# A hybrid decoder step: the LRU's convolution, its history and the SiLU of the GLA gate between the steps of the GLA heads

### Which function is being tuned?

```python
def _causal_dwconv(x, buf, w, b):            # width 4 for the LRU
    K, T = w.shape[0], x.shape[1]
    xe = jnp.concatenate([buf.astype(x.dtype), x], axis=1)
    y = xe[:, 0:T] * w[0] + b
    for k in range(1, K):
        y = y + xe[:, k:k + T] * w[k]
    return y, xe[:, T:]
...
    o, S_gla = _gla(q, k, v, log_a.reshape(B, T, H_GLA, DK_GLA), S_gla)
    o_gla = _head_rmsnorm(o, gla_norm_g) * jax.nn.silu(g_gate.astype(f32))
    xc, buf_lru = _causal_dwconv(l_x, buf_lru, lru_conv_w, lru_conv_b)
    h, h_lru = _rglru(xc, h_lru, lru_w_a, lru_b_a, lru_w_x, lru_b_x, lru_lambda)
    o_lru = h * jax.nn.gelu(l_gate.astype(f32))
...
    mixed = jnp.concatenate([o_gla, o_lru, o_ret], axis=-1).astype(hn.dtype)
    return mixed @ w_out, ...
```

### What was edited?

The convolution's first reader, `lcv` (the turned history), is a job of head 1; the convolution's six blocks run on VectorE in heads 2 and 3, one behind each of the levels 1, 3 and 5; the history that goes out (`lco0`, `lco1`) is turned and stored in head 2; ScalarE fills `XE` in head 1, and takes the gate's SiLU in head 3. Granules that stood behind `lcv` and `lco0` stand behind `bc0` and `gate0_0`. Buffers are moved so that they live long enough, and `CY` has one buffer in place of two.

```diff
@@ mixer_jobs
+        jobs += {1: ["lcv"], 2: ["lco0", "lco1"]}.get(h, [])
         jobs += [f"kt{h}", f"kv{h}_0", f"o{h}_0", f"o{h}_1", f"kv{h}_1"] + [f"kvs{h}_{i}" for i in range(4)]
-    jobs += ["hs", "lcv"] + [f"bc{j}" for j in range(6)] + ["lco0", "lco1"]
+    jobs += ["hs"] + [f"bc{j}" for j in range(6)]
@@ positions
-    many = {"lev0_0": 1, "hs": 2, "lcv": 1, "bc0": 3, "lco0": 2, "gate0_0": 2, "rvt0": 4, "rvt1": 2, "rvt2": 2, "lho0": 7,
+    many = {"lev0_0": 1, "hs": 2, "bc0": 4, "gate0_0": 4, "rvt0": 4, "rvt1": 2, "rvt2": 2, "lho0": 7,
@@ ScalarE: gla
                         his_to(POS[l, f"lev{h}_{k - 1}"] - LAG)
+                        if h == 1 and k == 3:
+                            drain()
+                            A(XE[:, :, 3:259], Z[:, 20:26, SP], ACT.Copy)
+                            A(XE[:, :, 259:347].rearrange("p j (b k) -> p j b k", k=11)[:, :, :, 3:11],
+                              Z[:, 20:26, SS].rearrange("p j (b k) -> p j b k", k=TS), ACT.Copy)
+                            signal(xe_ready)
...
                     if h + 1 < H:
                         gla_decay(l, h + 1, 0)
+                    else:
+                        A(Z[:, 14:20, :], Z[:, 14:20, :], ACT.Silu).then_inc(gates_ready, 1)
                     his_to(POS[l, f"lev{h}_6"] - LAG)
+                    if h == 2:
+                        take("lco0", l, OLC[:, 0:512], (0, 512), slice(0, 27)).then_inc(freed("lco0", l), 1)
+                        take("lco1", l, OLC[:, 512:768], (0, 256), slice(0, 27)).then_inc(freed("lco1", l), 1)
+                        signal(lru_rows)
@@ VectorE: gla
+                        if h >= 2 and k in (1, 3, 5):
+                            conv(3 * (h - 2) + k // 2)
+                    if h == 3:
+                        signal(xc_ready)
...
                     signal(att_ready)
+                    if h == 1:
+                        conv_state()
@@ VectorE: lru
-                V.memset(XE[:, :, 0:3], 0.0)
                 head_sums(0, "hs", l, DV)
-                b = job("lcv", l)[:, 0:192].rearrange("p (j c) -> p j c", j=6)
-                V.tensor_copy(xs[:, :, :, 0:3], b[:, :, 0:24].rearrange("p j (b k) -> p j b k", k=3))
-                V.tensor_copy(H0[:], b[:, :, 24:32]).then_inc(freed("lcv", l), 1)
-                drain()
-                dve.wait_ge(xe_ready, l + 1)
-                V.tensor_copy(LCO[:, :, 0:3], XE[:, :, 256:259])
-                V.tensor_copy(LCO[:, :, 3:27].rearrange("p j (b k) -> p j b k", k=3), xs[:, :, :, 8:11])
-                signal(lco_ready)
                 head_root(0, l)
-                conv(0)
-                conv(1)
-                conv(2)
-                signal(xc_ready)
                 head_scale(l, "bc", C_GN, 8, 14, 6, l * 3 + 1)
-                conv(3)
                 dve.wait_ge(mix_hi, l * 3 + 1)
                 dve.wait_ge(state_out, l * 256 + 128)
                 V.tensor_tensor(ML[:, 0:6, :], Z[:, 8:14, :], MHf[:, 0:6, :], ALU.subtract).then_inc(mix_ready, 1)
-                conv(4)
-                conv(5)
-                signal(xc_ready)
```

More of the change, by code:

```diff
@@ L245, in build @@
         RS = new("RS", [P, T], f32)
-        TMP = new("TMP", [P, 2, T], f32)
         TMP2 = new("TMP2", [P, 2, 64], f32)
@@ L251, in build @@
         C8 = new("C8", [P, 3, 6], f32)
+        H0 = new("H0", [P, 6, 8], f32)
         assert spot[0] <= nc.sbuf_usable_end, (spot[0], nc.sbuf_usable_end)
@@ L286, in build @@
         OSQ = at("OSQ", [P, 6, T], f32, m_at + 9216)
-        CY = at("CY", [P, 2, 344], f32, m_at + 16896)
+        GLR = at("GLR", [RANK, T], f32, m_at + 9216)
+        HR = [at("HRG", [H, 2, T], f32, m_at + 16896), at("HRR", [H, 2, T], f32, z_at + 26 * BLK)]
         GW = [at("GWA", [P, 6, 192], f32, m_at + 28160), at("GWX", [P, 6, 192], f32, m_at + 32768)]
-        OLC = at("OLC", [27, W3], f32, m_at + 37888)
+        OLC = at("OLC", [27, W3], f32, z_at + 28 * BLK)
         RVT = [at("RVT0", [P, WR], f32, m_at + 15360), at("RVT1", [P, WR], f32, m_at + 17408),
                at("RVT2", [64, WR], f32, m_at + 35840)]
-        XE = at("XE", [P, 6, 347], f32, z_at)
+        XE = at("XE", [P, 6, 347], f32, z_at + 40 * BLK)
+        CY = at("CY", [P, 344], f32, z_at + 40 * BLK + 8352)
+        LCO = at("LCO", [P, 6, 27], f32, z_at + 26 * BLK)
         AA = at("AA", [P, 6, T], f32, z_at)
-        H0 = at("H0", [P, 6, 8], f32, z_at + 7 * BLK)
         U0 = at("U0", [P, 6, 8], f32, z_at + 7 * BLK + 192)
-        LCO = at("LCO", [P, 6, 27], f32, z_at + 7 * BLK + 384)
         LHO = at("LHO", [P, 6, 9], f32, z_at + 7 * BLK + 1056)
@@ L525, in _ @@
                         gla_load(h)
+                    if h == 2:
+                        hold(lru_rows, l * 2 + 1)
+                        pool.dma_start(O["lconv_p"][l].rearrange("b k w -> (b k) w"), OLC[0:3, :]).then_inc(lru_out, 16)
+                        pool.dma_start(O["lconv_s"][l].rearrange("b k w -> (b k) w"), OLC[3:27, :]).then_inc(lru_out, 16)
                     hold(state_new, l * 8 + h + 1)
@@ L540, in _ @@
                                        src[:, hh, i0:i0 + n, :].rearrange("q i j -> i q j")).then_inc(lru_in, 16)
-                hold(lru_rows, l * 2 + 1)
-                pool.dma_start(O["lconv_p"][l].rearrange("b k w -> (b k) w"), OLC[0:3, :]).then_inc(lru_out, 16)
-                pool.dma_start(O["lconv_s"][l].rearrange("b k w -> (b k) w"), OLC[3:27, :]).then_inc(lru_out, 16)
                 hold(split_used, PANEL["z", l, 46].end)
@@ L612, in evict @@
                 elif p.kind == "glr":
-                    A(TMP[0:RANK, 0, :], src[0:RANK, 0, 0:T], ACT.Copy).then_inc(free, 1)
+                    A(GLR[:], src[0:RANK, 0, 0:T], ACT.Copy).then_inc(free, 1)
                 elif p.kind == "z":
@@ L616, in evict @@
                         act.wait_ge(job_done, job_value("lcv", p.l))
+                        act.wait_ge(lru_out, 64 * p.l + 32)
                     A(Z[:, p.i:p.i + 2, :], src[:, :, 0:T], ACT.Copy).then_inc(free, 1)
@@ L729, in lru @@
                 A(OSQ[:], Z[:, 8:14, :], ACT.Square).then_inc(osq_ready, 1)
[L730 to L733, removed]
                 his_to(POS[l, "hs"] - LAG)
                 act.wait_ge(hms_ready, l * 2 + 1)
-                A(TMP[0:H, 1, :], TMP[0:H, 1, :], ACT.Sqrt).then_inc(hrms_ready, 1)
-                A(Z[:, 14:20, :], Z[:, 14:20, :], ACT.Silu).then_inc(gates_ready, 1)
+                A(HR[0][:, 1, :], HR[0][:, 1, :], ACT.Sqrt).then_inc(hrms_ready, 1)
                 his_to(POS[l, "bc5"] - LAG)
@@ L741, in lru @@
                 act.wait_ge(mix_ready, l * 3 + 1)
[L742 to L745, removed]
                 for j in range(6):
@@ L797, in ret @@
                 act.wait_ge(hms_ready, l * 2 + 2)
-                A(TMP[0:H, 1, :], TMP[0:H, 1, :], ACT.Sqrt).then_inc(hrms_ready, 1)
+                A(HR[1][:, 1, :], HR[1][:, 1, :], ACT.Sqrt).then_inc(hrms_ready, 1)
                 his_to(POS[l, "rbc0"])
@@ L1052, in new_state, with conv_state, conv @@
                     signal(state_new)
+                xs = XE[:, :, 259:347].rearrange("p j (b k) -> p j b k", k=11)
+                def conv_state():
+                    b = job("lcv", l)[:, 0:192].rearrange("p (j c) -> p j c", j=6)
+                    V.memset(XE[:, :, 0:3], 0.0)
+                    V.tensor_copy(xs[:, :, :, 0:3], b[:, :, 0:24].rearrange("p j (b k) -> p j b k", k=3))
+                    V.tensor_copy(H0[:], b[:, :, 24:32]).then_inc(freed("lcv", l), 1)
+                    drain()
+                    dve.wait_ge(xe_ready, l + 1)
+                    V.tensor_copy(LCO[:, :, 0:3], XE[:, :, 256:259])
+                    V.tensor_copy(LCO[:, :, 3:27].rearrange("p j (b k) -> p j b k", k=3), xs[:, :, :, 8:11])
+                    signal(lco_ready)
+                def conv(j):
+                    w = [PAR[:, C_CW + 6 * k + j:C_CW + 6 * k + j + 1] for k in range(4)]
+                    V.tensor_scalar(CY[:], XE[:, j, 0:344], w[0], PAR[:, C_CB + j:C_CB + j + 1], ALU.mult, ALU.add)
+                    drain()
+                    for k in (1, 2):
+                        V.scalar_tensor_tensor(CY[:], XE[:, j, k:k + 344], w[k], CY[:], ALU.mult, ALU.add)
+                        drain()
+                    V.scalar_tensor_tensor(XC[:, j, SP], XE[:, j, 3:259], w[3], CY[:, SP], ALU.mult, ALU.add)
+                    V.scalar_tensor_tensor(XC[:, j, SS].rearrange("p (b k) -> p b k", k=TS), xs[:, j, :, 3:11], w[3],
+                                           CY[:, 256:344].rearrange("p (b k) -> p b k", k=11)[:, :, 3:11], ALU.mult, ALU.add)
+                    drain()
                 dve.wait_ge(masks_ready, l + 1)
@@ L1089, in head_sums @@
                 b = job(name, l)
-                V.tensor_scalar(TMP[0:H, 1, :], b[0:H, 0:T], 1.0 / width, EPS, ALU.mult, ALU.add).then_inc(freed(name, l), 1)
+                V.tensor_scalar(HR[n][:, 1, :], b[0:H, 0:T], 1.0 / width, EPS, ALU.mult, ALU.add).then_inc(freed(name, l), 1)
```

(41 more changed lines are left out.)

### What does the profiler show before the change?

The page is one execution under the profiler, slowest core; times in us unless marked ns, Lnnn a source line. Parts: engine busy times, 40 slices in busy tenths (PEclk is TensorE's granted clock), DMA queues, the critical chain, the costliest instruction groups (busy, mean ns, idle before and its releaser), DMA issues.

```text
span 3685.4 us, 58409 instructions
## 1 busy us (share of the span) xinstructions
PE 3470.7 (94%) x24056; PEld 3149.5 (85%) x24056; DVE 1927.1 (52%) x3745; ACT 1396.0 (38%) x2432; POOL 97.5 (3%) x159
## 2 busy tenths in 40 slices
PE   5899998898999999999999999898889999999998
PEld 1678876687888888888888999877889999999997
DVE  1344443556655445544554555537576646664664
ACT  0333332423433233333333544334254434443443
POOL 1000010001000000000000000100000000000000
PEclk7899998998999999999999999999999999999999
DMA  9676665743677667777775444434334454444443
GB/s 321 220 216 209 200 206 165 239 150 92 217 221 230 219 223 222 224 228 223 224 222 161 113 124 121 115 91 150 107 114 149 149 153 147 153 149 149 150 141 106
DMA packets 484122, 646.40 MB, mean 175 GB/s; under 512 B 25742, under 2 KB 427514, under 8 KB 483528
## 3 DMA queue, kind: packets, MB, share of 16 engines
q1 hardware_dynamic: 473472, 608.51, 52.7%
q0 software_dynamic: 10384, 34.16, 3.3%
HBM read 628.09 MB, written 14.49 MB: 174 GB/s over the span
## 4 chain that ended last, share of the span: by engine, by line
PE 85%; DMA 5%; DVE 4%; ACT 2%; issue 2%; DVEq 1%; ACTq 0%; POOL 0%; SPq 0%; POOLq 0%
PE PS L1310 83%; DMA RAW<-in_w_ada 2%; PE PS L1314 2%; DMA RAW<-in_w_in 1%; DVE WLO L886 1%; DMA RAW<-in_ffn_w_up 1%; PE PS L1327 1%; ACT WHI L601 1%; DVEq L877 1%; DMA RAW<-in_ffn_w_down 1%; DVE CY L1116 0%; DMA RAW<-in_w_out 0%; DVEq L900 0%; DVE TMP L1095 0%; DVEq L880 0%
## 5 line engine op out<-in xcount | busy, mean ns | idle before, releaser
L886 DVE TENSOR_TENSOR WLO<-RAW,WHI 128x512 fp32r<-128x512 f32 x1584 | 1044.0, 689 | 1217.6 <-ACT WHI L601 1201.7
L601 ACT ACTIVATE WHI<-RAW 128x512 fp32r<-128x512 f32 x1584 | 955.5, 627 | 1619.9 <-PE PS L1310 787.7
L1310 PE MATMUL PS<-HH,WHI 128*128 128x320 f32 (+1 forms) x4384 | 1405.4, 321 | 89.7 <-DVE WLO L886 55.9
L1310 PE MATMUL PS<-HL,WHI 128*128 128x320 f32 (+1 forms) x4384 | 1371.4, 313 | 0.0
L1310 PE MATMUL PS<-HH,WLO 128*128 128x320 f32 (+1 forms) x4384 | 1370.6, 313 | 0.0
L1310 PEld LDWEIGHTS PS<-HH,WHI 128*128 128x128 f32 (+1 forms) x4384 | 832.4, 190 | 187.4 <-issue 120.5
L1310 PEld LDWEIGHTS PS<-HL,WHI 128*128 128x128 f32 (+1 forms) x4384 | 833.0, 190 | 0.0
L1310 PEld LDWEIGHTS PS<-HH,WLO 128*128 128x128 f32 (+1 forms) x4384 | 831.7, 190 | 0.0
L1310 PE MATMUL PS<-MH,WHI 128*128 128x320 f32 x1920 | 616.0, 321 | 46.4 <-DVEq L900 27.0
L1310 PE MATMUL PS<-ML,WHI 128*128 128x320 f32 x1920 | 601.1, 313 | 0.0
L1310 PE MATMUL PS<-MH,WLO 128*128 128x320 f32 x1920 | 600.7, 313 | 0.0
(11 more groups left out here) (266 smaller groups left out, 1762.7 us busy)
## 6 DMA issues: line engine op xcount, KB each, us to landing
RAW<-in_w_ada SPq DMA_DIRECT2D x384, 512.0 KB, 4.5
RAW<-in_ffn_w_up SPq DMA_DIRECT2D x352, 512.0 KB, 3.6
RAW<-in_ffn_w_down SPq DMA_DIRECT2D x176, 512.0 KB, 3.8
RAW<-in_w_in SPq DMA_DIRECT2D x160, 512.0 KB, 3.9
RAW<-in_w_out SPq DMA_DIRECT2D x64, 512.0 KB, 3.7
RAW<-in_w_in SPq DMA_DIRECT2D x32, 384.0 KB, 4.1
ST<-in_state_gla POOLq DMA_DIRECT2D x8, 576.0 KB, 7.7
out_gla_s<-ST POOLq DMA_DIRECT2D x8, 576.0 KB, 4.2
```

Source lines behind the costliest of these rows:

```text
L601: A(WHI[:, g % 4], RAW[:, u % 4, c % 4:c % 4 + 2, :], ACT.Copy).then_inc(hi_ready, 1)
L886: V.tensor_tensor(WLO[:, g % 4], RAW[:, u % 4, c % 4:c % 4 + 2, :], WHI[:, g % 4].bitcast(f32), ALU.subtract).then_inc(split_ready, 1)
L1310: return nc.tensor.matmul(out, w, x, start=start, stop=stop)
```

### What were the times without the change?

| | |
|---|---|
| time, median of 3 (lowest, highest) | 3692.32 us (3686.79, 3693.62) |
| the profiled execution: time, span | 3687.15 us, 3685.4 us |
| TensorE busy, mean granted clock | 3470.7 us (94%), 0.962 |
| VectorE busy, ScalarE busy | 1927.1 us (52%), 1396.0 us (38%) |
| chain of work that ended last | TensorE 85%, DMA 5%, VectorE 4%, ScalarE 2% |
| SiLU of the GLA gate in layer 1 (ScalarE) | 1.81 us, behind a table load of 1.28 us |
| copies into `XE` in layer 1 (ScalarE) | 1.47 and 0.53 us |
| one split in layer 1: `WHI`, `WLO` | 0.63 us, 0.69 us |

### What was predicted before the run?

TensorE was taken to set the time, waiting on VectorE's splits behind the last GLA head. Gains of 13 to 14 us less 5 us give 8 to 9 us a layer, 17 us for both: 3675 us, range 3661 to 3690 us.

### Faster or slower?

The edit saved 0.8% of the run time.

| | before | after |
|---|---|---|
| time, median (lowest, highest), 4 runs each | 3689.56 us (3685.53, 3693.62) | 3661.39 us (3658.12, 3664.67) |
| ratio, 95% interval | | 0.992 [0.9903, 0.9937] |
| span of the profiled execution | 3685.4 us | 3656.3 us |
| TensorE busy, mean granted clock | 3470.7 us, 0.962 | 3459.1 us, 0.970 |
| VectorE busy, ScalarE busy | 1927.1 us, 1396.0 us | 1928.9 us, 1398.9 us |

The change takes 28.2 us off. VectorE and ScalarE do the same work as before; TensorE waits less, and its matmuls are in flight for 11.6 us less. In the kernel after, L1316 is the helper of the matmuls, L892 `WLO`, L603 `WHI`, L1075 to L1081 the convolution.

The account below looks back on a forecast made before the run.

Parts of the forecast that it names:

- What bounds the stretch: Behind the last GLA head TensorE waits for low halves of splits, 17.0 and 14.7 us, because VectorE runs convolution blocks first.
- The waits, 11 us a layer: Behind the last GLA head: the first wait nearly vanishes, about 7 us; of the second about 4 us go.
- the second wait: TensorE's later wait behind the last GLA head: 4 us stay for the gate product, MH and ML chain, about 4 go.
- TensorE's shorter busy time: Behind the last GLA head the granted clock, 0.70 in the first window, recovers in part: 2 to 4 us more a layer.
- The price, 3 to 7 us a layer: In heads 2 and 3 the moved blocks bring VectorE close to full; with head 3's SiLU this costs 3 to 7 us.
- Up to 1 us at each of six blocks: In heads 2 and 3 VectorE's chain of pick, difference and product may run out of its lead by this much.
- The other side, 3702 us: Blocks and SiLU with table load delay heads by full length, some 18 us a layer against 13 saved; slower: chance 0.06.

### Why was the prediction wrong?

It foresaw 17 us of gain, 3675 us, and 28 us were measured, 3661.39 us. The direction and the main cause held; the term of the sum for TensorE's busy time was far too small. "The stretch" below is the part of a layer behind the last GLA head, from the start of `OSQ` (the squares for the head sums) to the eviction of the LRU's first gate.

- **What bounds the stretch: right, and the main cause.** It said that behind the last GLA head TensorE waits for the low halves of the splits, because VectorE runs convolution blocks ahead of them. With only the six blocks put back behind the last head the changed kernel took 3683.03 us, 0.9994 of the kernel before [0.9983, 1.0005], where the whole change gave 0.992. TensorE's wait in the stretch went from 3.8 and 3.2 us (layers 0 and 1) to 16.3 and 16.6 us. The move of the blocks is the main cause of the gain.
- **The waits, 11 us a layer: near.** They fell by 10.9 us in layer 0 and 13.8 us in layer 1. About 4 us of the second wait were to stay, for the chain of the gate's product, `MH` and `ML`; 3.2 us stayed in layer 1. A short wait of 1.3 us ahead of the two long ones in layer 1 went too, which the prediction did not count.
- **TensorE's shorter busy time, entered as a recovering clock with 2 to 4 us a layer: the step that failed.** TensorE's busy time in the stretch fell by 6.5 and 7.8 us, 7.1 us on average; a second trace of the changed kernel gives 5.7 and 6.4 us. The mean clock there went from 0.84 and 0.83 to 0.92 and 0.96 (0.93 and 0.93 in the second trace). What the blocks do to the clock is near the forecast. With the blocks alone put back TensorE was busy for 4.5 and 3.3 us more than in the changed kernel, 3.6 and 1.9 us against its second trace. And with the waits of layer 1 of the old kernel filled by matmuls that nobody reads, the work that is needed was busy for 3.9 us less. What the sum lacked is the rest: with the blocks put back the busy time was still 2.1 and 4.4 us under that of the kernel before. These came with the other parts of the change, which the sum has as a price or not at all, and never as a gain. Of them 1.4 us are twelve small matmuls that turn the history, which left the stretch for the heads. What is left, about 3 us in layer 1, stays open: two traces of the changed kernel differ there by 1.4 us themselves.
- **The price, 3 to 7 us a layer: right on average, and in part by luck.** Heads 2 and 3 became 2.8 us longer in layer 0 and 8.3 us in layer 1, both outside the range, and 5.5 us on average. "Up to 1 us at each of six blocks" shows in layer 1 as six waits of 6.3 us in all. Layer 0 pays less: its heads 2 and 3 took 137.05 us before, against 115.18 us in layer 1, and in head 3 VectorE was busy for 31.47 us of 73.90 us, against 31.04 us of 63.07 us. So a block should find more room there; no run tests this. The SiLU, which was counted in the price, cost nothing there: with the SiLU alone back in its old place head 3 of layer 1 took 67.12 and 67.02 us in two runs, with the change 66.91 and 67.03 us.
- **The other side, 3702 us: it did not come.** It needed each block to delay a head by its full length of 2.5 us. VectorE's waits for TensorE in the picks (the masked copies into `ATT`) took part of it up: over most of heads 2 and 3 of layer 1 they went from 19.2 us (16 waits) to 9.4 us (10 waits).

The sum with the measured terms of the first pair of traces: 12.4 us of waits and 7.1 us of busy time, less 5.5 us in the heads, is 14 us a layer and 28 us for both.

Of the clock the Trainium skill says in "TensorE: Matmul & The Clock Gate", Part 1 on the clock gate: "the default state is throttled, and activity releases the throttle." The run with the filled waits agrees as far as the waits go: over the stretch of layer 1 the mean clock was 0.92, where the kernel before had 0.83. In one window of 10 us of that run it was 0.73 with TensorE busy all the time, so busy time by the records does not tell the clock by itself here.

### What carries over to other kernels?

Where one engine prepares the other's operands and runs its own program in order, read the longest run of foreign work between two of its preparations, and set it against the lead; work that isn't due yet is moved to places where the engine waits anyway. A wait of TensorE is to be priced with the slower matmuls that follow it: here some 2 to 4 us in layer 1 beside 12 to 13 us of wait. The move isn't free when the new place has little room: six blocks of 2.5 us brought some 6 us of short waits into the layer in which the heads are tight, and made the heads of the other about 3 us longer. And the parts that move along with the main one are terms of the sum too: here the work that they took out of the stretch and what it did to TensorE's busy time were left out of it.

### What was not expected of the hardware?

- The clock dips without a wait in the same window, too. In the run with the filled waits the window from 2390 to 2400 us has TensorE busy for all of its 10.00 us, and a mean clock of 0.73. From 2392.16 us on 16 matmuls with a broadcast of 4 rows run there, and the clock falls during them, between 2394 and 2395 us. The large matmuls behind them started at the lower of the two levels, 1.2 GHz, with 0.47 us of length for one, where 0.31 us is the length at 2.4 GHz. A dip of this kind stands in the last head of the kernel before (0.84 and 0.81 in the two windows from 2340 to 2360 us, with TensorE busy for all of them); small products of 8 columns are among the matmuls there. So filling a wait did not buy back all of the clock here.
- A stretch of the same program differs by some us from one execution to another, through the clock alone. Head 1 of layer 1, whose instructions are the same in all of these, took 50.98 us with a clock of 1.00 in the changed kernel, and 52.53 us with 0.97 in the runs with the blocks back and with the SiLU back. In the kernel before it took 53.58 us with 0.94, and in the run with the filled waits, which leaves it as it is, 50.52 us with 1.00. A difference of 2 to 3 us between two single traces carries no cause by itself.
